# Prompt attentions in query order, with the values' high and low part as one 128-column stationary operand

## The chip, the cores and the metric

One core of a Trainium2 chip runs the whole layer as one program. TensorE (PE) multiplies, with its weight loads shown as PEld; VectorE (DVE), ScalarE (ACT) and GpSimd (POOL) work element by element; SyncE (SP) issues the DMAs. The metric is the device time of one execution in microseconds, the median of the runs.

## What is computed

One inference step of a layer: a feed-forward block, a token mixer with two groups of eight heads, an output projection, and a second feed-forward block. 1024 prompt rows and 128 sample rows pass through it. The prompt part of the mixer is what matters here:

```
q (B,Tq,H,dk), k (B,Tk,H,dk), v (B,Tk,H,dv)
s = einsum('bqhd,bkhd->bhqk', q, k) * dk ** -0.5
mask = k_pos <= q_pos                      # forgetting attention (FoX), per frame
mask = chunk(k_pos) <= chunk(q_pos)        # latent attention (MLA), chunks of 64
if decay: s = s + (lq[t] - lk[s])          # FoX: cumulative log-forget sums
p = softmax(where(mask, s, -inf))
o = einsum('bhqk,bkhd->bqhd', p, v)
o = concat([o_mla, o_fox]) @ w_out
```

Each head has 1024 queries and keys and 64 value columns; a key is 96 wide in MLA and 64 in FoX. Masked blocks are left out, so that 36 of the 64 blocks of 128 queries by 128 keys are worked on per head.

## The kernel before

The stages run one after the other, each as a block in which every engine has an instruction list of its own, in order, held together by semaphores: first feed-forward block, input projection and latents, MLA for the prompt (`mla_prompt`), the samples' attention, FoX for the prompt (`fox_prompt`), `output_projection`, second feed-forward block.

To keep fp32 accuracy at the speed of the faster format (F32R), an operand x is split into a high part hi = round(x) and a low part lo = x - hi, and a product is made of three: hi hi + hi lo + lo hi (`split_product`, L60). The high part is an ACT copy, the low part a DVE subtraction.

Both prompt attentions call `prompt_attention` (L1452), which works in key order. A chunk (L1437) is 128 keys by up to 512 queries; there are 12 per head. For each, PE makes the scores with keys on the partitions (`score`), ACT takes the exp of them into `probs`, and PE uses `probs` as the stationary operand, 128 queries at a time, against the plain fp32 values with a column of ones (L1729): 36 matmuls of 65 columns per head. The ones' column gives the sums, and `normalise` (L1624, L1626) multiplies by the reciprocal once per half head. FoX stacks its parts into fewer products (`stacked=True`): two in place of three.

Since a key-order exp cannot have a bias per query, the maxima go into the product. `preparation` of a head transposes its q and k (staged by POOL), splits them, makes a rough product of the high parts (`rough`, L1683), takes the maxima over it (L1613), turns these into a row (L1692) and appends it to the operands. It runs one head ahead, spread over the steps of the head before; the first head's runs alone, with filler matmuls on PE between the steps (`spin`, L1734). FoX has fillers in each head too (L1663).

The attentions leave their output with rows on the partitions in `acc`. `output_projection` (L2327) turns each of the nine row tiles by eight transposes (`turn`, L2424), splits it (`split_high`, `split_low`) and multiplies by the split w_out, while `Boundary` normalises finished tiles behind it. All eight pieces of w_out are loaded at the start of FoX (L2324).

Of the kernel before, what the change touches and what calls it, by code (L numbers as in the profile page):

```python
# [1431 lines left out]
NM = 32 * 3  # L1432
KROWS = NM + PT
HALVES = SEQ // HALF
HT = HALF // P

CHUNKS = [(h, t, max(h * HALF, t * P)) for h in range(HALVES) for t in range((h + 1) * HT)]  # L1437
NCH = len(CHUNKS)
LAST_OF_HALF = [max(n for n, c in enumerate(CHUNKS) if c[0] == h) for h in range(HALVES)]

PREP_AT = {0: (0, 1), 1: (2, 3)}
MAX_AT = {3: (0, 1), 4: (2, 3), 5: (4,), 6: (5,), 7: (6,), 8: (7,)}
ROWS_AT = {9: 0, 10: 1}
PREP = 4
PASS = PREP // 2 + 1
SPIN_FIRST, SPIN_STEP = 4, 8
SPIN_AT = {1: 8, 3: 7}
DOUBLES = 4
assert NCH % 2 == 0 and KROWS <= P and HALVES == 2


def prompt_attention(nc, tag, ident, ident_bf, mask_bf, spin_cols, kdim, scale, loaded, load_count, stage_head, stage_ops, v_of, o_rows, o_at, load_next, stacked=False):  # L1452
# [6 lines left out]
    with Tools(nc, tag) as k:  # L1459
        q_st = [k.sb(f"q_st{b}", [P, PT, kdim]) for b in range(2)]  # L1460
        k_st = [k.sb(f"k_st{b}", [P, PT, kdim]) for b in range(2)]
        v_st = [k.sb(f"v_st{b}", [P, PT, VD + 1]) for b in range(2)]
        qT_hi = [k.sb(f"qT_hi{b}", [KROWS, SEQ], F32R) for b in range(2)]
        kT_hi = [k.sb(f"kT_hi{b}", [KROWS, SEQ], F32R) for b in range(2)]
        kT_lo = [k.sb(f"kT_lo{b}", [KROWS, SEQ], F32R) for b in range(2)]
        if stacked:
            q_both = [k.sb(f"q_both{b}", [P, SEQ], F32R) for b in range(2)]
            k_twice = [k.sb(f"k_twice{b}", [P, SEQ], F32R) for b in range(2)]
        else:
            qT_lo = [k.sb(f"qT_lo{b}", [KROWS, SEQ], F32R) for b in range(2)]  # L1470
        zero, one = k.sb("zero", [P, 1]), k.sb("one", [P, 1])
        nmax = [k.sb(f"nmax{b}", [P, PT, PT]) for b in range(2)]
        probs = k.sb("probs", [P, 2, HALF])
        inverse = k.sb("inverse", [P, 2, HALVES, HT])
        rough = k.ps("rough", [P, SEQ])
        turn = k.ps("turn", [P, 2, HALF])
        scores = k.ps("scores", [P, 2, HALF])
        out = k.ps("out", [P, HALVES, HT, P])
        cleared = k.sem("cleared")
        filled = k.sem("filled")  # L1480
        rows_by_dve, rows_by_act, next_rows = k.sem("rows_by_dve"), k.sem("rows_by_act"), k.sem("next_rows")
        maxima_hi = k.sem("maxima_hi")
        staged = k.sem("staged")
        v_staged = k.sem("v_staged")
        prepared = k.sem("prepared")
        prep_hi = k.sem("prep_hi")
        turn_out = [k.sem(f"turn_out{n}") for n in range(2)]
        rough_ready = k.sem("rough_ready")
        max_ok = k.sem("max_ok")
        rows_ready = k.sem("rows_ready")  # L1490
        s_ready = k.sem("s_ready")
        exp_ok = k.sem("exp_ok")
        pv_ok = k.sem("pv_ok")
        inverse_ok = k.sem("inverse_ok")
        o_taken = k.sem("o_taken")
        doubled = k.sem("doubled")
        CLEARS = 8 if stacked else 4

        def prep_parts(b, r):

            cols = slice(r // 2 * HALF, r // 2 * HALF + HALF)
            if stacked:
                st, hi, lo = (q_st, qT_hi, q_both[b][64:P, cols]) if r % 2 == 0 else (k_st, kT_hi, kT_lo[b][0:64, cols])
            else:
                st, hi, lo = (q_st, qT_hi, qT_lo[b][0:kdim, cols]) if r % 2 == 0 else (k_st, kT_hi, kT_lo[b][0:kdim, cols])
            return st[b], hi[b][0:kdim, cols], lo

        with k.block() as block:
# [4 lines left out]
            @block.gpsimd  # L1513
            def _(pool):
                pool.memset(zero[:, :], 0.0).then_inc(filled, 1)
                pool.memset(one[:, :], 1.0).then_inc(filled, 1)
                for b in range(2):
                    pool.memset(nmax[b][:, :, :], 0.0).then_inc(cleared, 1)
                    pool.memset(v_st[b][:, :, VD:VD + 1], 1.0).then_inc(cleared, 1)
                    if stacked:  # L1520
                        pool.memset(q_st[b][:, :, 64:64 + PT], 0.0).then_inc(cleared, 1)
                        pool.memset(k_st[b][:, :, 64:64 + PT], 1.0).then_inc(cleared, 1)
                if stacked:
                    pool.wait_ge(filled, 2)
                    pool.wait_ge(cleared, CLEARS)
                if load_count:
                    pool.wait_ge(loaded[0], 32)
                with pool.Fori(0, PAIRS) as i:
                    for b in range(2):

                        pool.wait_ge(prepared, i * (2 * PREP) + (b + 1) * PREP)
                        stage_head(pool, i * 2 + b, q_st[b], k_st[b], staged)

                        pool.wait_ge(pv_ok, i * (2 * NCH) + (b + 1) * NCH)
                        if load_count:
                            pool.wait_ge(loaded[1], 16)
                        pool.tensor_copy(v_st[b][:, :, 0:VD], v_of(i * 2 + b)).then_inc(v_staged, 1)
                        for h in range(HALVES if stacked else 0):
                            cols = slice(h * HALF, h * HALF + HALF)
                            pool.wait_ge(prep_hi, i * (2 * PREP) + (b * PREP + 2 * h + 2))  # L1540
                            pool.tensor_tensor(k_twice[b][0:64, cols], plain(kT_hi[b][0:64, cols]), zero[0:64, :].broadcast_to([64, HALF]), ALU.add).then_inc(doubled, 1)
                            pool.tensor_copy(q_both[b][0:64, cols], plain(qT_hi[b][0:64, cols])).then_inc(doubled, 1)

            @block.scalar
            def _(act):
                def exponent(n, b, s):
                    _, _, c0 = CHUNKS[s]
                    w = HALF - c0 % HALF
                    act.wait_ge(s_ready, n * NCH + (s + 1))
                    act.activation(probs[:, s % 2, 0:w], scores[:, s % 2, 0:w], ACT.Exp).then_inc(exp_ok, 1)  # L1550

                def preparation(n, b, step):
                    for r in PREP_AT.get(step, ()):
                        _, hi, _ = prep_parts(b, r)
                        act.wait_ge(prepared, n * PREP + (2 * PREP + r + 1))
# [9 lines left out]
                def head(n, b, follows):  # L1565
                    for s in range(NCH):
                        if s + 1 < NCH:
                            exponent(n, b, s + 1)
                        elif follows:
                            exponent(n + 1, 1 - b, 0)  # L1570
# [198 lines left out]
def fox_prompt(nc, ident, ident_bf, mask_bf, spin_cols, q_decay, k_decay, rows, loaded, o_rows, load_next):  # L1769
# [11 lines left out]
    def v_of(n):  # L1781
        return rows[2][:, :, bass.ds(n * VD, VD)]
# [844 lines left out]
```

## Time and profile before

| | |
|---|---|
| median of three runs | 2565.74 us (2563.72 to 2568.56) |
| span of the profiled execution | 2561.9 us; its own time is not printed beside it |
| PE busy | 2406.9 us, 94% |
| DVE, ACT, POOL busy | 1462.4, 922.2, 791.7 us |
| mean granted PE clock | 0.972 of full speed |
| MLA, FoX, output projection | about 1107 to 1294, 1443 to 1631, 1634 to 1748 us of the span |

Busy time is the union of the records of an engine. A matmul's record is longer than the distance to the next one, since matmuls are pipelined; the cost of one in a row of them is the distance between starts. ACT's and DVE's records overlap a little as well. A time in an "idle before" column says how long the engine had stood still and which engine's instruction ended that.

### The profile page before, as it was taken

The numbers are of one execution on the slowest core, as the hardware profiler recorded it, in microseconds if no ns is written. First come the engines' busy times: TensorE is split into PE (matmuls) and PEld (weight loads), VectorE is DVE, ScalarE is ACT, GpSimd is POOL, SyncE is SP. The second block draws the span as 40 slices with busy tenths as digits, with TensorE's granted clock in tenths as the row PEclk, the third lists the DMA queues.
The fourth block names the chain that finished last, engine by engine and source line by source line (L and its number), as shares of the span: only waits on it lengthen the run. The fifth ranks groups of instructions, "written<-read, shape, count | busy, mean of one in ns | idle before, by whom it ended". The sixth has DMA issues, their size and how long they took to land. (4 is left out here: it accounts for less than half of the span.)

```text
span 2561.9 us, 43347 instructions
## 1 busy us (share of the span) xinstructions
PE 2406.9 (94%) x15501; PEld 2162.4 (84%) x15501; DVE 1462.4 (57%) x2356; ACT 922.2 (36%) x1779; POOL 791.7 (31%) x701
## 2 busy tenths in 40 slices
PE   4999999999989999899989899996999999999985
PEld 4999999998867789778866688785999999998864
DVE  7766666655587323345533455446866666655576
ACT  6322222233454112444433355434322222233443
POOL 1544443434462000011011122023444344434452
PEclk8999999999999999899999999997999999999998
DMA  4344444367665221010054400123344444456663
GB/s 152 120 146 137 159 142 142 130 202 238 189 216 181 106 70 44 25 30 0 1 201 166 149 1 0 50 83 99 101 159 142 142 148 133 145 181 222 194 211 140
DMA packets 244152, 326.40 MB, mean 127 GB/s; under 512 B 31825, under 2 KB 138449, under 8 KB 242001
## 3 DMA queue, kind: packets, MB, share of 16 engines
q1 hardware_dynamic: 244048, 325.06, 38.5%
q8 instruction: 60, 0.98, 0.2%
q14 instruction: 44, 0.35, 0.0%
HBM read 230.31 MB, written 94.69 MB: 127 GB/s over the span
## 5 line engine op out<-in xcount | busy, mean ns | idle before, releaser
L62 PE MATMUL ffn_bank<-x_hi,ffn_w_w_hi 128*128 128x256 f32 (+1 forms) x2464 | 736.7, 299 | 24.3 <-DVE x_lo L969 24.3
L63 PE MATMUL ffn_bank<-x_lo,ffn_w_w_hi 128*128 128x256 f32 (+1 forms) x2464 | 734.5, 298 | 0.0
L64 PE MATMUL ffn_bank<-x_hi,ffn_w_w_lo 128*128 128x256 f32 (+1 forms) x2464 | 734.3, 298 | 0.0
L62 PEld LDWEIGHTS ffn_bank<-x_hi,ffn_w_w_hi 128*128 128x128 f32 x2464 | 472.5, 192 | 26.7 <-DVE x_lo L969 26.7
L63 PEld LDWEIGHTS ffn_bank<-x_lo,ffn_w_w_hi 128*128 128x128 f32 x2464 | 473.0, 192 | 0.0
L64 PEld LDWEIGHTS ffn_bank<-x_hi,ffn_w_w_lo 128*128 128x128 f32 x2464 | 472.8, 192 | 0.0
L738 POOL TENSOR_TENSOR ffn_split_dn_lo<-ffn_in_dn_raw,ffn_split_dn_hi 128x512 fp32r<-128x512 f32 x176 | 251.0, 1432 | 285.1 <-ACT ffn_split_dn_hi L805 281.1
L724 POOL TENSOR_TENSOR ffn_w_w_lo<-gu_raw,ffn_w_w_hi 128x512 fp32r<-128x512 f32 x176 | 239.6, 1363 | 300.9 <-ACT ffn_w_w_hi L755 300.9
L1001 DVE TENSOR_TENSOR ffn_split_a_lo<-ffn_in_a_raw,ffn_split_a_hi 128x512 fp32r<-128x512 f32 (+2 forms) x176 | 220.7, 1271 | 170.7 <-ACT ffn_split_a_hi L807 170.6
L62 PE MATMUL ffn_bank<-ffn_split_dn_hi,ffn_split_a_hi 128*128 128x512 f32 x704 | 278.2, 395 | 18.9 <-DVE ffn_split_a_lo L1001 15.8
L724 POOL TENSOR_TENSOR ffn_w_w_lo<-ffn_w_s,ffn_w_w_hi 128x512 fp32r<-128x512 f32 x132 | 193.7, 1469 | 299.3 <-ACT ffn_w_w_hi L755 299.3
L63 PE MATMUL ffn_bank<-ffn_split_dn_lo,ffn_split_a_hi 128*128 128x512 f32 x704 | 276.1, 392 | 0.0
L64 PE MATMUL ffn_bank<-ffn_split_dn_hi,ffn_split_a_lo 128*128 128x512 f32 x704 | 275.9, 392 | 0.0
L755 ACT ACTIVATE ffn_w_w_hi<-ffn_w_s 128x512 fp32r<-128x512 f32 x132 | 83.5, 633 | 379.3 <-DVE ffn_w_s L915 300.3
L755 ACT ACTIVATE ffn_w_w_hi<-gu_raw 128x512 fp32r<-128x512 f32 x176 | 110.3, 628 | 276.3 <-PE ffn_bank L64 273.9
L805 ACT ACTIVATE ffn_split_dn_hi<-ffn_in_dn_raw 128x512 fp32r<-128x512 f32 x176 | 111.4, 633 | 272.7 <-PE ffn_bank L64 221.8
L62 PEld LDWEIGHTS ffn_bank<-ffn_split_dn_hi,ffn_split_a_hi 128*128 128x128 f32 x704 | 133.3, 189 | 54.2 <-POOL ffn_split_dn_lo L738 20.3
L960 DVE TENSOR_TENSOR ffn_w_a_st<-ffn_w_u,ffn_w_gate 128x320 f32<-128x320 f32 (+1 forms) x176 | 166.7, 986 | 0.1
L64 PEld LDWEIGHTS ffn_bank<-ffn_split_dn_hi,ffn_split_a_lo 128*128 128x128 f32 x704 | 133.3, 189 | 28.2
L63 PEld LDWEIGHTS ffn_bank<-ffn_split_dn_lo,ffn_split_a_hi 128*128 128x128 f32 x704 | 133.3, 189 | 26.9
L62 PE MATMUL ffn_bank<-in_hi,all_xT_hi 128*128 128x512 f32 (+2 forms) x360 | 131.3, 365 | 6.6 <-DVE all_xT_lo L181 6.6
L63 PE MATMUL ffn_bank<-in_lo,all_xT_hi 128*128 128x512 f32 (+2 forms) x360 | 130.8, 363 | 0.0
(401 smaller groups left out, 3948.1 us busy)
## 6 DMA issues: line engine op xcount, KB each, us to landing
gu_raw<-in_w_ffn_gu SPq DMA_DIRECT2D x88, 512.0 KB, 5.2
ffn_w_w_raw<-in_w_ffn_down SPq DMA_DIRECT2D x22, 1024.0 KB, 5.0
a_rows<-ffn_w_a_st SPq DMA_DIRECT2D x44, 512.0 KB, 2.9
t_rows<-ffn_w_w_raw SPq DMA_DIRECT2D x88, 256.0 KB, 2.4
s_rows<-ffn_w_a_st SPq DMA_DIRECT2D x88, 256.0 KB, 2.3
ffn_in_dn_raw<-in_w_ffn_down SPq DMA_DIRECT2D x88, 256.0 KB, 3.7
ffn_in_dn_raw<-t_rows SPq DMA_DIRECT2D x88, 256.0 KB, 3.4
ffn_in_a_raw<-s_rows SPq DMA_DIRECT2D x88, 256.0 KB, 3.2
```

The source lines that it names most:

```text
L62: pe.matmul(out, w_hi, x_hi, start=first, stop=False)
L63: pe.matmul(out, w_hi, x_lo, start=False, stop=False)
L64: return pe.matmul(out, w_lo, x_hi, start=False, stop=last)
L724: pool.tensor_tensor(w_lo[n][:, :, :], raw, plain(w_hi[n][:, :, :]), ALU.subtract).then_inc(w_lo_ok, 1)
L738: pool.tensor_tensor(dn_lo[e][:, :], dn_raw[r][:, :], plain(dn_hi[e][:, :]), ALU.subtract).then_inc(dn_lo_ok, 1)
L755: act.activation(w_hi[n][:, :, :], raw, ACT.Copy).then_inc(w_hi_ok, 1)
L805: act.activation(dn_hi[e][:, :], dn_raw[r][:, :], ACT.Copy).then_inc(dn_hi_ok, 1)
L960: dve.tensor_tensor(a_st[at.b][:, col:col + CW[c]], up[c][:, :], gate[c][:, :], ALU.mult).then_inc(prod_ok, 1)
L1001: dve.tensor_tensor(a_lo[e][:, c0:c1], a_raw[r][:, c0:c1], plain(a_hi[e][:, c0:c1]), ALU.subtract).then_inc(a_lo_ok, 1)
```

## The change

`prompt_attention` goes; `mla_prompt` and `fox_prompt` are written out, for all 8 heads without loops. They work in query order: a row is 128 queries by all visible keys, `ROWS` = 64 rows per attention. Scores now have queries on the partitions, so DVE takes the maximum from the scores themselves, and ACT's exp has it as bias and adds up the sums (`accum_out`). POOL multiplies the row by the reciprocal. PE transposes it in blocks of 128 (groups of up to four blocks, two PSUM buffers); ACT and DVE split the turned blocks. The values' high and low part lie side by side as a 128-column stationary operand `vv`; PE runs the turned probabilities' high part and then their low part through it, for each half of 512 queries. The output has the product with the values' high part on partitions 0 to 63 and that with the low part on 64 to 127; ACT copies the latter and DVE adds the halves. The preparation of the next head is now only the transposes and splits of q and k, at rows t = 1 to 4.

The output is left turned, so that `output_projection` transposes only the samples' tile. FoX's decay goes through two transposes and small DMAs into the operands' rows. Two pieces of w_out are loaded at the start of FoX, six after the last q and k transposes. The fillers are gone. The core of the diff, MLA's lists (FoX's are the same but for the operands, with `double` on POOL for the second copies of the high parts):

```diff
-def prompt_attention(nc, tag, ident, ident_bf, mask_bf, spin_cols, kdim, scale, loaded, load_count, stage_head, stage_ops, v_of, o_rows, o_at, load_next, stacked=False):
...
+PREP_STEP = {1: 0, 2: 1, 3: 2, 4: 3}
+PV_LATE = {0: (0, 1), 1: (2, 3), 2: (4, 5), 3: (6, 7)}
+PV_EARLY = {6: (0, 1), 7: (2, 3)}
+V_STEP, LATE_OUT_STEP, EARLY_OUT_STEP = 3, 4, 0
+NP_ROWS = 3
+LEAD = 2
...
+            @block.tensor
...
+                def score(g):
...
+                    if g >= LEAD:
+                        pe.wait_ge(exped, g - LEAD + 1)
+                    for c0 in range(0, cols, HALF):
...
+                        last = split_product(pe, scores[:, g % 2, at], qT_hi[b][0:QW, t * P:t * P + P], qT_lo[b][0:QW, t * P:t * P + P],
+                                             kT_hi[b][0:QW, at], kT_lo[b][0:QW, at], True, not diagonal)
+                    last = pe.matmul(scores[:, g % 2, cols - P:cols], ident_bf[:, :], mask_bf, start=False, stop=True)
+                    last.then_inc(scored, 1)
...
+                def flip_row(g):
+                    pe.wait_ge(normed, g + 1)
+                    for x, k0, k1 in groups_of(g):
+                        if x >= 2:
+                            pe.wait_ge(pt_lo, x - 1)
+                        for c in range(k0, k1):
+                            last = pe.transpose(flip[:, x % 2, (c - k0) * P:(c - k0) * P + P], p[:, g % NP_ROWS, c * P:c * P + P], ident[:, :])
+                        last.then_inc(flipped, 1)
...
+                def values(n, h, pieces):
...
+                        pe.matmul(dst, vv[b][:, c, :], high, start=(c == 0), stop=False)
+                        last = pe.matmul(dst, vv[b][:, c, :], low, start=False, stop=(c == HT * (h + 1) - 1))
...
+                for g in range(-LEAD, ROWS):
+                    n, t = divmod(g, PT)
+                    if g + LEAD < ROWS:
+                        score(g + LEAD)
+                    if g >= 0:
+                        flip_row(g)
+                        if n + 1 < H and t in PREP_STEP:
+                            prep(n + 1, PREP_STEP[t])
+                        if n and t in PV_LATE:
+                            values(n - 1, 1, PV_LATE[t])
+                        if t in PV_EARLY:
+                            values(n, 0, PV_EARLY[t])
+                values(H - 1, 1, range(PT))
...
+            @block.scalar
...
+                    act.activation(p[:, g % NP_ROWS, 0:cols], scores[:, g % 2, 0:cols], ACT.Exp, bias=nmax[:, g:g + 1], accum_out=total[:, g:g + 1]).then_inc(exped, 1)
...
+                for g in range(-LEAD, ROWS):
+                    n, t = divmod(g, PT)
+                    if g >= 0:
+                        weights_high(g)
+                    if g + LEAD < ROWS:
+                        exponent(g + LEAD)
+                    if g >= 0:
+                        if n + 1 < H and t in PREP_STEP:
+                            high(n + 1, PREP_STEP[t])
+                        if t == V_STEP:
+                            v_high(n)
+                        if n and t == EARLY_OUT_STEP:
+                            take_low(n - 1, 0)
+                        if n and t == LATE_OUT_STEP:
+                            take_low(n - 1, 1)
...
+            @block.vector
...
+                for g in range(-LEAD, ROWS):
+                    n, t = divmod(g, PT)
+                    if g + LEAD < ROWS:
+                        maximum(g + LEAD)
+                    if g >= 0:
+                        weights_low(g)
+                        if n + 1 < H and t in PREP_STEP:
+                            low(n + 1, PREP_STEP[t])
+                        if n and t == EARLY_OUT_STEP:
+                            take(n - 1, 0)
+                        if n and t == LATE_OUT_STEP:
+                            take(n - 1, 1)
+                    if g + LEAD < ROWS:
+                        invert(g + LEAD)
...
             @block.gpsimd
...
+                    pool.tensor_scalar(row, row, inverse[:, g:g + 1], None, ALU.mult).then_inc(normed, 1)
...
+                for g in range(-LEAD, ROWS):
+                    n, t = divmod(g, PT)
+                    if g + LEAD < ROWS:
+                        normalise(g + LEAD)
...
-                turn(0)
-                turn(1)
+                turn_sample()
...
-                    if t + 2 < TT:
-                        turn(t + 2)
```

## Rows read from the trace of the kernel before

**Rows 1.** Page, its first line: span and instructions of the profiled execution.

```profile
span 2561.9 us, 43347 instructions
```

**Rows 2.** Stages: length, busy us (instructions) per engine, PE clock, DMA share, GB/s.

```profile
1107.00:1132.00 25.00, 22.20 (x161) 17.03 (x161) 11.68 (x16) 11.59 (x16) 6.63 (x17) 0.89 0.26 76
1132.00:1294.00 162.00, 161.57 (x1220) 139.47 (x1220) 77.83 (x130) 69.16 (x137) 12.06 (x21) 1.00 0.00 1
1296.00:1443.00 147.00, 134.83 (x1140) 98.47 (x1140) 62.33 (x165) 49.62 (x91) 20.56 (x68) 0.97 0.54 196
1443.00:1468.00 25.00, 20.95 (x155) 15.80 (x156) 11.85 (x16) 10.62 (x16) 8.00 (x28) 0.93 0.44 171
1468.00:1631.00 163.00, 158.45 (x1222) 133.25 (x1219) 78.81 (x130) 85.02 (x165) 34.84 (x70) 1.00 0.00 1
...
1638.00:1748.00 110.00, 109.78 (x535) 91.84 (x535) 51.62 (x92) 39.03 (x84) 25.03 (x8) 1.00 0.25 86
```

**Rows 3.** Waits, 1132 to 1294: who for whom, us in total, times, longest.

```profile
ACT mla_probs L1550 <- PE mla_scores L1711: 53.5, 62, 1.5
```

**Rows 4.** Instructions on a tile: ns min/median/max, first and last start; value matmuls, both attentions.

```profile
L1729 PE MATMUL mla_out<-mla_v_st,mla_probs x576: 220/275/324, 1132.0 to 1293.3; 128*128 128x65 f32 x192
...
L1729 PE MATMUL fox_out<-fox_v_st,fox_probs x576: 220/275/324, 1468.4 to 1630.5; 128*128 128x65 f32 x192
```

**Rows 5.** Order of time, PE, MLA: start, us, instruction; one 512-column score chunk.

```profile
1185.81 0.47 PE L62 MATMUL mla_scores<-mla_qT_hi,mla_kT_hi 104*128 104x512 f32 x1
1186.12 0.39 PE L63 MATMUL mla_scores<-mla_qT_lo,mla_kT_hi 104*128 104x512 f32 x1
1186.35 0.40 PE L64 MATMUL mla_scores<-mla_qT_hi,mla_kT_lo 104*128 104x512 f32 x1
```

**Rows 6.** Order of time, PE, sample stage: eight transposes of probabilities, and the next.

```profile
1365.79 1.09 PE L2211 MATMUL dec_pT_ps<-all_ident,dec_p_sb 128*128 128x128 f32 x8
1366.72 0.38 PE L2215 MATMUL dec_scores<-all_ident,dec_p_sb 128*16 128x128 f32 x2
```

**Rows 7.** Instructions by line: MLA's maxima over 128 to 1024 keys; exp; its table load.

```profile
L1613 DVE TENSOR_REDUCE mla_nmax<-mla_rough x64: 291/754/1225, 1116.9 to 1274.0; 128x1 f32<-128x128 f32 x8, 128x1 f32<-128x256 f32 x8, 128x1 f32<-128x384 f32 x8, 128x1 f32<-128x512 f32 x8
...
L1550 ACT ACTIVATE mla_probs<-mla_scores x96: 278/544/600, 1131.1 to 1292.8; 128x512 f32<-128x512 f32 x48, 128x384 f32<-128x384 f32 x16, 128x256 f32<-128x256 f32 x16, 128x128 f32<-128x128 f32 x16
...
L1550 ACT ACT_TABLE_LOAD  x1: 1283/1283/1283, 1129.8 to 1129.8; - x1
```

**Rows 8.** Order of time, sample stage: a maximum, its exp with bias pointer and accumulator.

```profile
1376.42 0.71 DVE L2103 TENSOR_REDUCE dec_nmax<-dec_scores 128x1 f32<-128x528 f32 x1 [1.16 <-PE dec_scores L2202]
...
1377.16 0.70 ACT L2071 ACTIVATE dec_p_sb<-dec_scores,dec_nmax 128x528 f32<-128x528 f32 x1 [5.16 <-DVE dec_nmax L2103]
1377.76 0.19 ACT L2071 ACTIVATION_READ_ACCUMULATOR dec_p_sb<-dec_scores,dec_nmax 128x1 f32 x1
```

**Rows 9.** Order of time, MLA: one q copy on ACT, two low parts on DVE.

```profile
1195.34 0.59 ACT L1559 ACTIVATE mla_qT_hi<-mla_turn 96x512 fp32r<-96x512 f32 x1
...
1195.96 0.69 DVE L1609 SCALAR_TENSOR_TENSOR mla_qT_lo<-mla_turn,mla_qT_hi 96x512 fp32r<-96x512 f32 x1 [0.96 <-ACT mla_qT_hi L1559]
1196.57 0.68 DVE L1609 SCALAR_TENSOR_TENSOR mla_kT_lo<-mla_turn,mla_kT_hi 96x512 fp32r<-96x512 f32 x1
```

**Rows 10.** Groups by shape, POOL: count | busy us, mean ns | idle before.

```profile
L724 POOL TENSOR_TENSOR ffn_w_w_lo<-gu_raw,ffn_w_w_hi 128x512 fp32r<-128x512 f32 x176 | 239.6, 1363 | 300.9 <-ACT ffn_w_w_hi L755 300.9
...
L1537 POOL COPY mla_v_st<-up_rows_kv_rows 128x512 f32 x8 | 4.9, 616 | 129.4 <-PE mla_out L1729 129.4
```

**Rows 11.** Order of time, PE, output projection: its start, and one group of transposes.

```profile
1634.38 1.94 PE L2424 MATMUL outp_flip<-all_ident,all_acc 128*128 128x128 f32 x8 [3.65 <-PEq L34]
...
1638.48 0.47 PE L62 MATMUL outp_prod<-outp_hi,outp_xT_hi 128*128 128x512 f32 x1
...
1649.97 1.04 PE L2424 MATMUL outp_flip<-all_ident,all_acc 128*128 128x128 f32 x8
1650.76 0.49 PE L62 MATMUL outp_prod<-outp_hi,outp_xT_hi 128*128 128x512 f32 x1
```

More of the change, by code:

```diff
@@ L1448 @@
-DOUBLES = 4
-assert NCH % 2 == 0 and KROWS <= P and HALVES == 2
-def prompt_attention(nc, tag, ident, ident_bf, mask_bf, spin_cols, kdim, scale, loaded, load_count, stage_head, stage_ops, v_of, o_rows, o_at, load_next, stacked=False):
[L1459 to L1499, printed above, removed]
-            cols = slice(r // 2 * HALF, r // 2 * HALF + HALF)
[L1502 to L1506, printed above, removed]
@@ new lines, with groups_through, groups_of @@
+ROWS = H * PT
+GROUPS = [(t, k0, min(k0 + HT, t + 1)) for t in range(PT) for k0 in range(0, t + 1, HT)]
+NG = len(GROUPS)
+PREP = 4
+PREP_STEP = {1: 0, 2: 1, 3: 2, 4: 3}
[4 more added lines that the diff above has]
+LEAD = 2
+def groups_through(g):
+    n, t = divmod(g, PT)
+    return n * NG + sum(1 for a, _, _ in GROUPS if a <= t)
+def groups_of(g):
+    n, t = divmod(g, PT)
+    return [(n * NG + x, k0, k1) for x, (a, k0, k1) in enumerate(GROUPS) if a == t]
@@ new lines, in _, with low, key_low, maximum @@
+            @block.vector
+            def _(dve):
+                def low(n, r):
+                    src, hi, lo, factor = part(n, r)
+                    dve.wait_ge(hi_ok, PREP * n + r + 1)
+                    dve.scalar_tensor_tensor(lo, src, factor, plain(hi), ALU.mult, ALU.subtract).then_inc(lo_ok, 1)
+                def key_low(hf):
+                    cols = slice(hf * HALF, hf * HALF + HALF)
+                    dve.wait_ge(key_hi, hf + 1)
+                    dve.tensor_tensor(kT_lo[0][NOPE:QW, cols], key_bank(hf), plain(kT_hi[0][NOPE:QW, cols]), ALU.subtract).then_inc(key_lo, 1)
+                def maximum(g):
+                    n, t = divmod(g, PT)
+                    dve.wait_ge(scored, g + 1)
+                    dve.tensor_reduce(nmax[:, g:g + 1], scores[:, g % 2, 0:(t + 1) * P], axis=AX.X, op=ALU.max, negate=True).then_inc(maxed, 1)
+                def weights_low(g):
+                    hi, lo, cols = weights(g)
+                    for x, k0, k1 in groups_of(g):
+                        dve.wait_ge(pt_hi, x + 1)
+                        dve.tensor_tensor(lo[:, k0:k1, cols], flip[:, x % 2, 0:(k1 - k0) * P].rearrange("p (k n) -> p k n", n=P), plain(hi[:, k0:k1, cols]), ALU.subtract).then_inc(pt_lo, 1)
+                def take(n, h):
+                    dve.wait_ge(low_out, 2 * n + h + 1)
+                    dve.tensor_tensor(acc[n % 2 * VD:n % 2 * VD + VD, h * HT:h * HT + HT, n // 2 * P:n // 2 * P + P], out_of[h][0:VD, :].rearrange("p (t n) -> p t n", n=P),
+                                      low_rows[:, :].rearrange("p (t n) -> p t n", n=P), ALU.add).then_inc(o_taken, 1)
+                def invert(g):
+                    dve.wait_ge(exped, g + 1)
+                    dve.reciprocal(inverse[:, g:g + 1], total[:, g:g + 1]).then_inc(inverted, 1)
+                low(0, 0)
+                low(0, 1)
+                key_low(0)
+                low(0, 2)
+                low(0, 3)
+                key_low(1)
+                for g in range(-LEAD, ROWS):
+                    n, t = divmod(g, PT)
+                    if g + LEAD < ROWS:
[10 more added lines that the diff above has]
+                        invert(g + LEAD)
+                for h in range(HALVES):
+                    take(H - 1, h)
@@ L1523, in _ @@
[L1523 to L1542, printed above, removed]
```

699 lines of the change are left out of this document (435 added, 264 removed).

## The prediction

> **What bounds the kernel now.** I read the table of stages first, then the waits inside the two attention stages, then single instructions. The span is 2561.9 us [rows 1], 3.8 under the 2565.74 us median of the runs shown; I make the sum as a difference in that one execution and put it on the median. The change touches three stages only: the prompt's latent attention (called MLA), its forgetting attention (FoX) and the output projection. In both attentions TensorE (PE) is busy nearly throughout once the heads run, 161.57 of 162 us and 158.45 of 163 [rows 2], and ACT waits for scores, not the other way round [rows 3]. A head takes (1293.3 - 1132.0) / 8 = 20.2 us in MLA and (1630.5 - 1468.4) / 8 = 20.3 in FoX [rows 4]. But ahead of each there are 25 us (1107 to 1132, 1443 to 1468) in which one head is prepared with nothing behind it [rows 2]. The output projection is bound by PE, 109.78 of 110 us [rows 2].
>
> **The change, part by part.** *PE per head.* The score columns stay 4608 per product, three products in MLA and two in FoX. Removed: the rough pass for the maxima, the transposes of the maxima, the 36 value matmuls in plain fp32, and FoX's filler matmuls. Added: 36 transposes of probabilities and 24 value matmuls over 2 x 4608 columns. Matmuls of 512 columns follow each other at 0.23 us, the first after another kind at 0.31 [rows 5]; a transpose of probabilities costs (1366.72 - 1365.79) / 8 = 0.116 [rows 6]. MLA: scores 27 x 0.23 + 8 x 0.08 + 8 masks at about 0.05 (an estimate, a quarter of a 512) = 7.3; 36 x 0.116 = 4.2; 16 q and k transposes 1.9; values 18 x 0.23 plus switches 4.5. Sum **17.9**; FoX, with nine 512-column matmuls fewer, **15.8**. If PE stayed the bound this would be 2.3 and 4.5 us better per head.
>
> *The path I think takes over.* The order on DVE is: maximum of row g+2, low part of the turned row g, perhaps q/k low part and output addition, and last the reciprocal of row g+2, which waits for that row's exp on ACT. So the next maximum is not issued until ACT has done the previous exp: maximum, exp, ACT's q/k copy, DVE's q/k low part, output addition, reciprocal run in series, once per 128-query row. Prices, with k tiles of 128 keys in a row: the maximum M(k) runs from 0.291 to 1.225 us [rows 7], so 0.291 + 0.133(k-1). The exp is to have a pointer as bias and an accumulator. The stage in between has just that: 0.70 for 528 columns and an accumulator read until 1377.95, together 0.79 [rows 8]; with the slope of (0.600 - 0.278) / 3 = 0.107 per tile [rows 7], E(k) = 0.455 + 0.107(k-1). A hand-over is 0.03 (DVE ends 1377.13, ACT starts 1377.16) [rows 8]. A 512-column ACT copy is 0.59, of which 0.10 overlaps what went before (the accumulator read starts 0.10 before the exp's end [rows 8]); the DVE low part after it takes 0.69, and two of these follow at 0.61 [rows 9]. The reciprocal adds some 0.05 behind other DVE work, 0.16 behind a wait.
>
> The eight rows of a head, t = 0 to 7, each with M and E of row t+2:
> t=0 has the output halves' ACT copy and DVE addition: 0.56 + 0.67 + 0.49 + 0.03 + 0.69 + 0.05 = 2.49.
> t=1, 2, 3 have a q/k copy and low part, 1.21 together: 0.69 + 0.78 + 1.21 + 0.05 = 2.73, then 2.97 and 3.21.
> t=4 has both, the second addition at 0.61: 1.09 + 1.10 + 1.21 + 0.61 + 0.05 = 4.06.
> t=5 has neither: 1.22 + 1.20 + 0.16 = 2.59.
> t=6 and 7 have the short next rows (k = 1, 2); there the split of the turned row ends last. t=6: the second ACT copy is out at about 0.9, DVE's low part of its 384 columns 0.56, reciprocal and hand-overs 0.3: 1.75. t=7: PE has two PSUM buffers for transposes and may refill the second only when row 6's low part has been read, so that it is through at about 0.75; then 0.2 to the copy, 0.6 for it, 0.85 for the low parts: 2.4.
> Sum **22.2** per head. PE's share of the same steps (1.8 to 2.8) fits under each but the last two, so FoX gains only about 0.1: 22.1. GpSimd (POOL) normalises the rows off this path if it costs no more than its copy, 0.616 for 512 and hence about 1.1 us for 1024 [rows 10]; the trace has no multiply by a per-row scalar there. The other end is its two-input instruction, 1.363 for 512, about 2.6 for 1024. I take the copy, which also streams one input, and keep the other as a rival.
>
> *Ahead and behind.* The long preparation goes: no fills, no rough pass. What is left in MLA: six groups of four transposes, which I let run at 1.2 GHz since PE stands idle ahead of them (the whole preparation is at 0.89 now [rows 2]), 6 x 4 x 0.232 = 5.6; a copy and a low part 1.3; two leading rows (M + E + 0.16) 2.0; start 0.5; exp's table load 1.3 [rows 7]: 10.7. In FoX the table is there, but the decay rows go by way of two transposes, two copies and DMAs: I take 10 (no row for these DMAs' landing; 9 to 13). Behind the last head: 16 value matmuls, 13 x 0.23 = 3.0, then copy and addition 1.3: 4.6 with hand-overs, against 1.2 now. The last head prepares no next one, but at t=1 to 3 PE (2.5 with the values) then ends last: about 18.7; the first adds no older output, -1.8.
> MLA after: 10.7 + 7 x 22.2 + 18.7 - 1.8 + 4.6 = 187.6; before: 25 + 161.3 + 1.2 = 187.5. **+0.1**.
> FoX after: 10 + 7 x 22.1 + 18.7 - 1.8 + 4.6 = 186.2; before 25.3 + 162.1 + 1.2 = 188.6. **-2.4**.
>
> *Output projection.* The attentions now leave their output turned, so seven groups of eight transposes leave PE's product loop (the samples' own group moves to the start): 7 x (1650.76 - 1649.97 = 0.79) plus the slower first matmul behind each, 0.08: -6.1. At the start the split no longer waits for a transpose: now 1634.38 to 1638.48 is 4.1 us [rows 11]; two copies, a weight copy and three low parts in a chain are 2.6: -1.5. **-7.6**. Six of the eight loads of w_out move behind the last q/k transposes of FoX, more than a head (22 us) before the end; the core moves about nothing then, 1 GB/s [rows 2], so I cost this at nothing; were it uncovered, the split would wait for up to 3 MB.
> The decay's own DMAs wait on SP for a finished head; only the w_out loads are queued behind them, and each has a head's time.
> Sum: +0.1 - 2.4 - 7.6 = -9.9; **2556 us**.
>
> **The rivals.**
> *PE stays the bound.* If DVE's and ACT's steps overlap more than a strict series, a head tends to 17.9 and 15.8 plus switches and waits, say 19.5 and 18.5. For it: DVE's own sum per head (maxima 6.1, low parts about 6.3, q/k 2.6, additions 1.3, reciprocals about 1) is 17.3. Against: the reciprocal closes each round. 7.5 x (2.7 + 3.6) = -47: 2509; halfway 2532.
> *POOL's normalising comes last, and the kernel ends slower.* At 2.6 us for a 1024 row it exceeds the steps t=6 (1.75) that lie between a row's reciprocal and its transposes; it decides from about 1.8 us for 1024 columns. Rows 6 and 7 of a head then hold up PE and with it ACT's copies by about 0.5 and 1.3: up to 16 x 1.8 = +29, 2585. The Trainium skill, GPSIMD Engine Reference, 4.1 Engine selection, calls one-input work there roughly line-rate; by it the sum stays 2556.
> *Hand-overs cost more than 0.03.* At 0.10 more, with about 4.5 per step and 128 steps, +58: 2614. Against: most waits in this trace end within 0.05.
> *The PE clock falls.* With FoX's filler matmuls gone PE is idle a quarter of the time, and a third of its work is transposes. If it stood at 1.2 GHz throughout, PE would need 35.8 and 31.6 per head: 8 x (13.6 + 9.5) = +185, 2741. Against: the sample stage, where PE is busy 134.83 of 147 us, much of it with transposes, holds 0.97 [rows 2]. The Trainium skill, TensorE: Matmul & The Clock Gate, Part 4, holds that transposes do not count as busy the way matmuls do; this would speak for the fall, and rows 2 speak against it.
> *It does not do what it says*: the two passes could cost more than two (a new 128-column operand for each, as for the scores, whose loads lie under the 0.23 us spacing [rows 5]); I allow 1 us per head, inside the forecast's range.
>
> **How the numbers follow.** About 0.2% (5 us) is what a measurement of this kernel can tell from no change. Forecast, 2556 with its own range 2540 to 2573 (1 us per head either way): 0.46, of which 0.29 faster, 0.13 same, 0.04 slower. PE-bound: 0.20, faster. POOL: 0.17, nearly all slower (0.02 same). Hand-overs: 0.09, slower. Clock: 0.04, slower. The rest, 0.04, I divide: 0.01 faster, 0.01 same, 0.02 slower. Faster 0.50, same 0.16, slower 0.34. The range of 2520 to 2595 leaves out the better part of the PE-bound case, most of the hand-over case and the clock: 2 in 10.
>
> **What would show it.** In the trace after: 22 us between the same row of two heads; DVE's waits naming ACT's exp (at the reciprocal) and q/k copies, not PE; PE busy about 80% in MLA and 72% in FoX at a clock of 1.00; the time from a stage's first instruction to its first value matmul not above 15 us; no transposes between the products of the output projection. It is wrong if PE has no gaps in a head (first rival), if PE waits for POOL (second), if POOL's 1024-column multiply takes over 1.8 us, or if the clock falls under 0.9 in either attention.

## The result and the profile after

The changed kernel takes 2623.04 us (median of four runs, 2620.78 to 2626.50), the kernel before beside it 2565.91: a ratio of 1.0228, 95% interval 1.0213 to 1.0242, or **57.1 us slower**. The forecast was 2556 us, 9.9 faster. First the stages of the profiled execution (span 2619.0 us): the heads of MLA, the heads of FoX, the output projection. Columns are as in [rows 2].

```profile
1116.00:1306.00 190.00, 156.09 (x907) 129.69 (x908) 123.75 (x261) 119.77 (x268) 120.58 (x72) 0.90 0.00 1
...
1472.00:1688.00 216.00, 150.62 (x815) 120.92 (x816) 124.45 (x261) 119.96 (x268) 136.12 (x99) 0.82 0.05 19
1698.00:1806.00 108.00, 107.22 (x483) 88.98 (x484) 65.85 (x94) 41.65 (x87) 25.77 (x8) 0.96 0.25 88
```

Three things differ from [rows 2]: the heads of both attentions take longer (190 and 216 us against 162 and 163), PE is no longer busy throughout, and its granted clock has gone from 1.00 to 0.90 and 0.82. From a stage's first instruction to the last output addition MLA takes 1107.14 to 1313.26, 206.1 us (187.5 before in the prediction's sum, +18.6), FoX 1462.33 to 1695.30, 233.0 us (188.6 before in that sum, +44.4). From the output projection's first instruction to the transposes behind its last product it is 107.7 against 113.4 us, -5.6. These three make the 57 us.

Who waits for whom, MLA between 1116 and 1306, then FoX between 1472 and 1688 (us in total, times, longest; `flip` are the transposes of the probabilities, `turn` the buffer of the first value products):

```profile
PE mla_flip L1561 <- POOL mla_p L1727: 27.7, 17, 3.3
...
PE fox_flip L1870 <- POOL fox_p L2032: 34.8, 21, 3.4
DVE fox_nmax L1981 <- PE fox_scores L1862: 25.2, 8, 3.9
PE fox_turn L1887 <- issue: 16.7, 7, 2.7
```

PE waits for POOL's normalising about twice a head, for 3.3 and 3.4 us at most. In FoX its first value matmul waits besides, for "issue", that is for something the profile doesn't name. Groups by shape on POOL tell the price of the normalising (busy us, mean ns of one):

```profile
L2032 POOL TENSOR_SCALAR fox_p<-fox_p,fox_inverse 128x1024 f32<-128x1024 f32 x8 | 22.7, 2843 | 0.0
L1727 POOL TENSOR_SCALAR mla_p<-mla_p,mla_inverse 128x512 f32<-128x512 f32 x8 | 12.5, 1564 | 9.7 <-DVE mla_inverse L1696 9.7
L1727 POOL TENSOR_SCALAR mla_p<-mla_p,mla_inverse 128x128 f32<-128x128 f32 x8 | 4.8, 602 | 2.5 <-DVE mla_inverse L1696 2.5
```

That is 0.28 us and 0.32 more for every 128 columns: 2.84 us for a full row, where the forecast had 1.1 and, as its other end, 2.6.

**Where in a head.** The start of DVE's maximum marks a round, so the distance from the maximum over k tiles to the next is step t = k - 3 of the forecast (k = 1 and 2 are t = 6 and 7). Medians, read in order of time. Those of t=6 and 7 count the two rows that lead the stage as well; over the seven heads that have a next one, t=6 is 0.1 higher in MLA, and in the runs below up to 0.2 higher in either attention.

| us | t=0 | 1 | 2 | 3 | 4 | 5 | **6** | 7 | sum |
|---|---|---|---|---|---|---|---|---|---|
| forecast, MLA | 2.49 | 2.73 | 2.97 | 3.21 | 4.06 | 2.59 | **1.75** | 2.40 | 22.2 |
| after, MLA | 2.58 | 2.69 | 2.93 | 3.15 | 4.01 | 2.55 | **3.94** | 2.45 | 24.3 |
| after, FoX | 2.59 | 2.79 | 2.91 | 3.26 | 4.01 | 2.55 | **6.79** | 3.01 | 27.9 |

Six steps agree within 0.1 us, t=7 does in MLA. Nearly all of the attentions' error is one step, t=6, and what of it reaches t=7 in FoX: 2.2 us a head in MLA and 5.0 + 0.6 in FoX, 8 x 7.8 = 62 us, against a miss of 67.

That step in order of time, MLA (start, us, instruction, idle time before and what ended it):

```profile
1227.76 0.23 PE L1552 MATMUL mla_scores<-all_mask_bf,all_ident_bf 128*128 128x128 bf16 x1
...
1228.73 5.97 POOL L1727 TENSOR_SCALAR mla_p<-mla_p,mla_inverse 128x896 f32<-128x896 f32 x3 [0.78 <-DVE mla_inverse L1696]
...
1229.67 1.01 DVE L1687 TENSOR_TENSOR mla_late_lo<-mla_flip,mla_late_hi 128x512 fp32r<-128x512 f32 x2
...
1231.11 0.27 DVE L1681 TENSOR_REDUCE mla_nmax<-mla_scores 128x1 f32<-128x128 f32 x1
1231.31 1.35 PE L1561 MATMUL mla_flip<-all_ident,mla_p 128*128 128x128 f32 x7 [3.32 <-POOL mla_p L1727]
...
1232.30 0.78 PE L1578 MATMUL mla_turn<-mla_early,mla_vv 128*128 128x512 f32 x1
...
1232.88 0.63 PE L1579 MATMUL mla_turn<-mla_early,mla_vv 128*128 128x512 f32 x1
...
1233.30 0.52 PE L1578 MATMUL mla_turn<-mla_early,mla_vv 128*128 128x384 f32 x1
...
1234.95 0.42 DVE L1681 TENSOR_REDUCE mla_nmax<-mla_scores 128x1 f32<-128x256 f32 x1 [1.05 <-PE mla_scores L1552]
```

The POOL line is three rows one after another, of 896, 1024 and 128 columns; the first is done at 1228.73 + 2.52 = 1231.25. PE, idle since 1228.0, starts row 6's transposes right then. But the buffer that the first of them go into comes free only when DVE has split the first half of row 5, in the two instructions that begin at 1229.67: even with POOL at no price PE would have stood idle for some 2 us. Behind the idle time PE runs at the lower of its two levels, 1.2 GHz. The granted clock is 0.50 between 1232.2 and 1234.9:

```profile
1232.20:1234.90 2.70, 2.70 (x12) 2.41 (x11) 1.22 (x3) 1.29 (x4) 2.50 (x2) 0.50 0.01 3
```

The two value matmuls of 512 columns are followed after 0.58 and 0.42 us; at a clock of 1.00 such distances are 0.31 and 0.23 [rows 5]. Transposes, value matmuls and scores follow one another there, and DVE's next maximum waits for the last of them.

### The profile page after: what moved, and what is told of

Its sections match the earlier page's. It is cut to its first block and busy times, and to the rows that moved or that the text cites. A ratio compares the mean times of both kernels' runs of the same rounds, so it can differ in the third digit from the quotient of the medians.

```text
span 2619.0 us, 41318 instructions
## 1 busy us (share of the span) xinstructions
PE 2367.1 (90%) x14523; PEld 2119.7 (81%) x14523; DVE 1557.2 (59%) x2614; ACT 1000.1 (38%) x2013; POOL 990.8 (38%) x743
## 5 line engine op out<-in xcount | busy, mean ns | idle before, releaser
L62 PE MATMUL ffn_bank<-ffn_split_dn_hi,ffn_split_a_hi 128*128 128x512 f32 x704 | 277.6, 394 | 19.3 <-DVE ffn_split_a_lo L1001 16.0
L1727 POOL TENSOR_SCALAR mla_p<-mla_p,mla_inverse 128x128 f32<-128x128 f32 (+3 forms) x64 | 110.2, 1723 | 69.8 <-DVE mla_inverse L1696 69.6
```

The source lines that it names most:

```text
L62: pe.matmul(out, w_hi, x_hi, start=first, stop=False)
L1727: pool.tensor_scalar(row, row, inverse[:, g:g + 1], None, ALU.mult).then_inc(normed, 1)
```

## The experiments

Differences are to the kernel before in the same set of runs (its medians were 2562.3 to 2565.9).

**e1: POOL's price.** POOL copies each row onto itself, so the normalising is left out.

```diff
-pool.tensor_scalar(row, row, inverse[:, g:g + 1], None, ALU.mult).then_inc(normed, 1)
+pool.tensor_copy(row, row).then_inc(normed, 1)
```

> In both attentions GpSimd (POOL) copies a row of probabilities onto itself instead of multiplying it by its reciprocal total; the normalising is thereby left out, every instruction, wait and order of the change is kept. This is the price that the forecast had taken (0.616 us for 512 columns, about 1.1 for 1024) in place of the measured 2.84 for 1024. Theory 'POOL's multiply comes last': the steps t=6 and t=7 of a head return to about 1.75 and 2.4 us, a head to about 22.2, PE's waits for POOL go, the clock goes back above 0.95, and the time is the forecast's, 2550 to 2570. Rival 'the clock falls by itself', because FoX's filler matmuls are gone and PE idles a quarter of the time: the clock in FoX stays under 0.87 and the time over 2590. Rival 'FoX's own POOL work' (doubling of q and k, low part of v): MLA returns to 22.2 per head, FoX stays above 24.5, time 2575 to 2590.

Measured: 2596.28 us, ratio 1.0126 (1.0109 to 1.0143), +34.0 instead of +57.1. The copy takes 1.04 us for 1024 columns, as assumed, and t=6 falls to 2.71 in MLA and 4.94 in FoX, not to 1.75. So the price is 23 us of the loss. Both rivals may hold part of the rest: the clock is 0.93 and, in FoX, 0.86, and FoX's step stays longer than MLA's. Besides, PE still waits 19.5 us in MLA (7 times) for DVE's split of row 5. FoX's step, POOL in order of time and the matmul that waits:

```profile
1560.92 1.04 POOL L2032 COPY fox_p<-fox_p 128x1024 f32<-128x1024 f32 x1 [1.56 <-DVE fox_inverse L1996]
...
1561.92 1.27 POOL L2036 TENSOR_TENSOR fox_v_vv<-fox_x_rows,fox_v_vv 128x512 fp32r<-128x512 f32 x1
...
1563.29 0.77 PE L1887 MATMUL fox_turn<-fox_early_hi,fox_v_vv 128*128 128x512 f32 x1 [1.40 <-DVE fox_late_lo L1987]
```

The matmul starts 0.1 behind the end of POOL's low part of v (1561.92 + 1.27 = 1563.19), although the profile names DVE, whose work came last of those that it saw.

**e5, e9: v's low part in FoX.** `if g >= 0 and t == V_STEP + 2:` becomes `t == V_STEP`, that is t=3, with a wait of POOL for its own result; e5 with the copy, e9 with the multiply.

> As the run with the copy (normalising left out), and in FoX the low part of v is made on POOL at t=3 instead of t=5, so that it no longer stands behind row 7's copy when the first value matmul (t=6) needs it. In the run with the copy, the step t=6 takes 2.71 us in MLA and 4.94 in FoX, t=7 2.40 and 3.01. Theory 'FoX's extra is v's low part on POOL': PE's wait of 1.4 us ahead of the first value matmul goes and with it the work behind it, t=6 and t=7 of FoX together fall by 1.4 to 2, a head to about 24.3, the time by 11 to 16 to 2580 to 2585. Rival 'that wait is DVE's low part of the turned row, as the trace names it': no change, 2592 to 2600.

> The change as it is, computing everything, with one thing moved: in FoX the low part of v is made on POOL at t=3 and not at t=5 behind two rows' multiplies (5.34 us). Theory 'POOL's order in FoX costs as much as its multiply': FoX's t=6 falls from 6.79 us towards MLA's 3.94 and t=7 from 3.01 to 2.45, so about 3 us per head, 24 in all: 2596 to 2603. Rival 'the two multiplies themselves are last, and v's low part stands in their shadow': 2615 to 2625.

Measured: e5 2573.47 us, ratio 1.0038 (1.0023 to 1.0052), +9.0; e9 2597.77, ratio 1.0130 (1.0113 to 1.0147), +33.7. In FoX t=6 falls from 4.94 to 2.73 and from 6.79 to 4.11. So the place of v's low part costs 23 to 25 us with either price. e5 gained more than expected: FoX's head fell by 2.6 us and not by 1.4 to 2, since the work behind the wait moves up too, and MLA's, where nothing was changed, by 0.2. The rivals are out, and the releaser printed in e1 was the wrong one.

**e6, e4: PE's idle time filled.** In e6, on top of e5, ahead of row 6's transposes (written here without the last head's own wait; the same in FoX with its own tiles):

```diff
+pe.wait_ge(lo_ok, PREP * (n + 2))
+for _ in range(12):
+    pe.matmul(turn[:, :], qT_hi[n % 2][0:QW, 0:P], kT_hi[n % 2][0:QW, 0:HALF], start=True, stop=True)
 pe.wait_ge(normed, g + 1)
```

> As the run with copy and early low part of v (normalising left out), and at t=6 of every head, where PE stands idle for 3 us ahead of the transposes of row 6, PE does twelve matmuls of 512 columns whose result is overwritten (12 x 0.23 = 2.8 us). Theory 'what is left of t=6 is PE at 1.2 GHz behind that idle time': the clock stays above 0.95, t=6 falls to the forecast's 1.75 to 2.0 in both attentions, a head to 22.1 to 22.4, the time to 2550 to 2568, which is the forecast's. Rival 'the chain of transposes, copy and low part is longer than forecast at either clock': clock up, time within 6 us of the run without the filling, or more.

> The change as it is, and while PE waits for POOL in front of row 6's transposes it does eight matmuls of 512 columns whose result is overwritten (in FoX eight more ahead of the first value matmul of the head). POOL's work and every wait stay; only PE's idleness is taken away. Theory 'POOL's multiply comes last': the wait itself sets the time, the clock rises towards 1 but the time stays within 10 us of 2623, 2613 to 2630. Rival 'the fallen clock is the cost': the clock shares of 0.90 and 0.82 mean about 4.8 us of a head at half clock in MLA and 9.8 in FoX, so up to 2.4 and 4.9 us of PE's work per head, and the time falls by 30 to 58, 2565 to 2593.

Measured: e6 2561.81 us, ratio 0.9991 (0.9981 to 1.0001), -2.6; t=6 is 2.07 and 2.04, a head 22.2 and 22.4. The windows of e5 and e6 (MLA then FoX of each):

```profile
1113.00:1300.00 187.00, 154.24 (x934) 129.26 (x933) 126.09 (x265) 122.03 (x274) 53.45 (x72) 0.94 0.01 2
1460.00:1660.00 200.00, 153.70 (x864) 125.88 (x863) 135.02 (x278) 129.71 (x287) 68.31 (x97) 0.88 0.05 17
```

```profile
1113.00:1300.00 187.00, 171.50 (x1047) 141.00 (x1045) 128.47 (x272) 124.34 (x279) 55.36 (x76) 0.98 0.02 7
1460.00:1660.00 200.00, 170.79 (x996) 136.78 (x997) 137.64 (x284) 131.68 (x291) 68.07 (x97) 0.98 0.08 28
```

With 96 matmuls more in each attention that compute nothing, the rest is done 11.7 us sooner, at a clock of 0.98. With POOL at the copy's price, v early and the clock up the forecast's machine stands: 22.2 and 22.4 a head against its 22.2 and 22.1.

The same shows inside e5, without any filling. Two of MLA's seven heads that have a next one keep a clock of 1.00, five fall to 0.50 for 3.1 to 3.4 us. Here are t=6 and 7 of the fourth head, which fell, and of the fifth, which did not; PE had been idle for 2.80 and 2.99 us ahead of their transposes:

```profile
1198.94:1204.11 5.17, 5.17 (x29) 4.70 (x26) 3.29 (x9) 2.98 (x8) 1.34 (x2) 0.67 0.00 0
1222.35:1226.45 4.10, 3.96 (x29) 3.33 (x27) 3.10 (x10) 2.92 (x9) 1.34 (x2) 1.00 0.01 2
```

In the two heads at 1.00, t=6 and 7 take 1.83 and 2.26 us (forecast 1.75 and 2.40); in the five others the two together take 5.2 to 5.6 in place of 4.1. So the fallen clock is a cost by itself. What keeps it up in two heads is not shown.

e4 (eight matmuls, in the changed kernel as it is) took 2626.71 us, ratio 1.0253 (1.0236 to 1.0270), +64.4. The time is where the theory 'POOL's multiply comes last' put it, but the run decides nothing: its matmuls stand behind a wait for DVE's split of row 5 (15.4 us in 7 times, MLA), so they begin where PE has been idle already. The clock only came to 0.92 and 0.91, and MLA's t=6 grew from 3.94 to 5.15.

**e12, e13: the form of the multiply.** In e12 MLA multiplies by the constant 0.5 (normalising left out there), and FoX uses the form that e13 uses in both attentions, on top of e9:

```diff
+pool.tensor_tensor(row, row, inverse[:, g:g + 1].to_broadcast([P, (t + 1) * P]), ALU.mult).then_inc(normed, 1)
```

> A look at the price of POOL's instruction by its form, with every wait and order of the change kept. In MLA the row is multiplied by the constant 0.5 in place of the reciprocal read from a 128 x 1 column (normalising left out there); in FoX the multiply is a two-input one, the reciprocal's column repeated along the row as the second input. Measured so far for 1024 columns: 2.84 us with the factor from a column, 1.04 for a copy. Theory 'it is the column that is read as a factor': the constant costs about 1.1, the two-input form about 2.6 (1.363 for 512 elsewhere). Rival 'any arithmetic with a factor on POOL costs so much': the constant 2.5 to 2.84.

> The change with v's low part early in FoX and the normalising done as a two-input multiply, the reciprocal's column repeated along the row: 1.89 us for 1024 columns in place of 2.84, and everything is computed. Without the price changed the time was 2597.8, with a copy of 1.04 us (normalising left out) 2573.5. Theory 'POOL's price sets t=6 from about 1.8 us for 1024 columns on', as the forecast put it: 1.89 is just there, so nearly all of the 24 us come back, 2573 to 2580. Rival 'every microsecond of POOL counts in t=6': in proportion to the price, 24 x 0.95 / 1.80 = 13 us less, 2582 to 2588.

e12 was run once, for these rows alone (groups by shape):

```profile
L1727 POOL TENSOR_SCALAR mla_p<-mla_p 128x1024 f32<-128x1024 f32 x8 | 22.2, 2771 | 0.8
...
L2032 POOL TENSOR_TENSOR fox_p<-fox_p,fox_inverse 128x1024 f32<-128x1024 f32 x8 | 15.2, 1894 | 6.5 <-DVE fox_inverse L1996 6.5
```

The constant is nearly as dear as the column, 2.77 us, so the first theory falls and the rival's figure (2.5 to 2.84) is right. But the two-input form with a repeated column is cheaper by a third, so "any arithmetic with a factor" is too wide. It is this form of instruction that is dear. Nor is every two-input form cheap. In the kernel before, POOL adds two whole tiles of this size in place:

```profile
L215 POOL TENSOR_TENSOR all_acc<-all_acc,outp_exit_resid 128x1024 f32<-128x1024 f32 x9 | 28.4, 3152 | 123.3 <-DVE all_acc L205 123.3
```

e13 runs the cheaper form. Measured, e13: 2578.07 us, ratio 1.0054 (1.0037 to 1.0071), +14.6, where e9 had +33.7. At 1.89 us 19 of the 25 us that the copy gives (e9 to e5) are back, more than the 13 of a gain in proportion, so the first theory holds roughly: t=6 is 2.36, 2.89 and 3.95 in MLA and 2.73, 2.77 and 4.11 in FoX for 1.04, 1.89 and 2.84 us. Between 1.89 and 2.84 us each microsecond counts for 1.1 in MLA and 1.4 in FoX. MLA's 2.36 is e5's; e1, with the same instructions there, had 2.71: the clock fell in six of its seven heads, in e5 in five.

**e2, e3, e10, e7, e8, e11: who ties DVE and ACT.** Everything is computed in these. e2 lets the exp of a row run three rows ahead of its transposes, not two, which gives POOL one step more (LEAD 3, NP_ROWS 4, score banks still two). e3 adds to it that the reciprocal stands behind the next maximum. e10 adds both parts of v at t=0; e7 adds the order below on ACT, the exp last in a step; e8 adds filling to e7. e11 is e9 with that order alone.

```diff
 weights_high(g)
-exponent(g + LEAD)
 high(n + 1, PREP_STEP[t])
 ...
 take_low(n - 1, 1)
+exponent(g + LEAD)
```

> Computes everything; POOL's multiply keeps its price, but has one more step's time: the exp of a row runs three rows ahead of its transposes instead of two, with four buffers of probabilities instead of three (sized by the longest row that each holds, so that they fit); the score banks stay two. POOL's sum per head, 13.8 us in MLA and 17.5 in FoX, then lies beside 22.2. Theory 'POOL's multiply comes last, because two rows' lead leave it less than 2.84 us': PE's waits for POOL go, clock above 0.95, 2550 to 2570, near the run with the copy. Rival 'POOL's throughput' (its sum with hand-overs fills a head) or 'the clock by itself': 2590 or more.

> As the run with three rows' lead, and the reciprocal of a row is issued on VectorE (DVE) only behind the maximum of the next row, so that DVE no longer stands waiting for that row's exp on ACT. Theory 'DVE and ACT work in series because of the reciprocal': a head falls from 22.2 towards PE's own 17.9 in MLA and 15.8 in FoX, at least to halfway, 2509 to 2535. If the series is not what sets a head's time: within 5 us of the run with three rows' lead alone.

> The faster kernel of the last set with one part undone: the exp stands again ahead of the copies in ACT's order (three rows' lead, the late reciprocal and the early v remain). Theory 'ACT's q/k copy behind the exp ties DVE and ACT into a series': the time goes back to 2615 less FoX's wait for v, 2590 to 2600, that is some 50 us more than with the exp last. Rival 'the early v and the lead made that gain': within 10 us of 2544.

> Computes everything. Three rows' lead and the late reciprocal as before; v's two parts are made at t=0; and on ACT the exp of a row is issued last in a step, behind the copy of the turned row, of q or k and of the output's low half. In the run with the late reciprocal alone DVE still waited 0.8 to 1.1 us in each of the steps t=1 to 4 for ACT's q/k copy, which stands behind the exp. Theory 'it is this copy, not the reciprocal, that ties DVE and ACT into a series': the steps t=0 to 4 lose 0.8 to 1 us each, 4 to 5 us per head, and FoX's step t=6 its wait for v: 2615 - 18 - 16 x 4 to 5 = 2517 to 2535. Rival 'the round closes elsewhere, PE at 1.2 GHz and the split of the turned rows set the time': only FoX's wait goes, 2590 to 2600.

> As the run with the exp last, and PE does four matmuls at t=5 and eight at t=6 (512 columns each, overwritten later) where it stood idle for 0.9 and 2.0 us ahead of the transposes. Theory 'PE's fallen clock lengthens the steps behind its idle time': clock above 0.95 and 1 to 1.5 us per head less than without, 16 to 24 us. Rival 'PE has room there': within 6 us, or slower by the filling itself where the idle time is gone.

> The change with v's low part early in FoX and the exp last in ACT's order, but with two rows' lead and the reciprocal at the end of DVE's step, as the change has it. Theory 'there are two ties, the q/k copy behind the exp and the reciprocal behind the exp, and with one of them left DVE still waits in every step': within 12 us of the run with the early v alone, on either side. Rival 'the reciprocal never was a tie': most of the 50 us come without the late reciprocal, 2545 to 2565.

| run | us | ratio to before (95%) | difference | us per head, MLA, FoX |
|---|---|---|---|---|
| e2 lead 3 | 2609.62 | 1.0182 (1.0165 to 1.0199) | +47.3 | 23.8, 27.2 |
| e3 and reciprocal late | 2614.81 | 1.0201 (1.0184 to 1.0218) | +52.5 | 23.7, 27.2 |
| e10 and v at t=0 | 2590.13 | 1.0098 (1.0078 to 1.0119) | +26.1 | 24.0, 24.3 |
| e7 and exp last | **2544.05** | 0.9920 (0.9904 to 0.9937) | -20.4 | 20.3, 21.2 |
| e8 and filling | 2562.64 | 0.9987 (0.9971 to 1.0004) | -1.8 | 22.2, 20.9 |
| e11 e9 and exp last | 2576.36 | 1.0050 (1.0033 to 1.0066) | +12.3 | 23.0, 23.0 |

e2 took PE's waits for POOL away in MLA, and little came of it: what ends PE's idle time there now is DVE's split of the row before, and in FoX v's low part. MLA between 1120 and 1290, FoX between 1470 and 1660, e2:

```profile
PE mla_flip L1562 <- DVE mla_late_lo L1688: 20.6, 14, 2.3
...
PEld fox_turn L1888 <- issue: 18.5, 7, 2.6
```

So e2's theory (2550 to 2570 us) fails: it gained 10 us. e3 was expected to free DVE and did not. Its waits, MLA between 1120 and 1290, then the same wait in e7:

```profile
DVE mla_qT_lo L1672 <- ACT mla_qT_hi L1609: 14.2, 14, 1.0
DVE mla_kT_lo L1672 <- ACT mla_kT_hi L1609: 13.2, 14, 1.0
```

```profile
DVE mla_qT_lo L1672 <- ACT mla_qT_hi L1609: 0.6, 1, 0.6
```

In e3 DVE doesn't stand at the reciprocal, but in the same round it waits for ACT's q or k copy, which is queued behind the exp. With the exp last that wait is gone, and e7 is 46 us faster than e10, as expected. e11 shows that the order on ACT alone, with the reciprocal still closing the step, gives 21 us, between the two theories. The reciprocal alone moved gave nothing (e3), the order alone 21 (e11 against e9), the order with the reciprocal moved 46 (e7 against e10). How much of the other 25 is the reciprocal's is not shown, since e7 has three rows' lead too and no run has the lead and the order without the late reciprocal. Part is POOL's: in MLA between 1120 and 1290 PE waits for it for 24.0 us in e11 (17 times) and for 0.2 in e7 (once). DVE's waits at the reciprocal are 8.7 us in e11 there and 0.9 in e7.

e8 says nothing on the clock: its four matmuls at t=5 wait for the last q/k low part (9.9 us in 7 times, MLA) ahead of transposes that were ready. t=5 and 6 of MLA grow from 1.67 and 2.31 to 2.78 and 3.17 (with three rows' lead the maximum over k tiles opens step t = k - 4). Its runs lie between 2553 and 2568 us.

**e14: the best of both**, e7 with the two-input multiply.

> The fastest kernel so far (three rows' lead, late reciprocal, early v, exp last; 2544.05) with the two-input multiply on POOL. In that kernel PE waited 19.3 us for POOL in FoX between 1460 and 1630 and 0.2 in MLA. Theory 'POOL's price is what is left there': FoX loses these waits, 12 to 20 us, 2524 to 2534. Rival 'the waits are filled by something else' (DVE's split of the turned rows, as in MLA): less than 6 us.

Measured: 2534.50 us, ratio 0.9878 (0.9861 to 0.9894), -29.0, everything computed. That is 8.6 less than e7 by the differences, short of the first theory's 12 to 20 and above the rival's 6, so each has a part. FoX's waits for POOL (19.3 us in e7) are gone, and DVE's split of the turned rows, 1.0 us there in e7, stands in for most of them:

```profile
PE fox_flip L1871 <- DVE fox_late_lo L1988: 13.9, 15, 1.6
```

## Why the prediction was wrong

- **Which series bounds a head: right.** DVE and ACT in series, steps t=0 to 5 within 0.1 us, maxima 0.27 to 1.21 and exps 0.36 to 1.12 us as priced, and PE with gaps. e6 reaches 22.2 and 22.4 a head. What closes the round was told in half: the prediction names the reciprocal, but with it moved (e3) the q/k low part, which waits for a copy behind the exp, closes the round as before (e7, e11).
- **POOL's normalising: the step that failed first.** "I take the copy, which also streams one input, and keep the other as a rival": the price was 2.84 us, outside both ends (1.1 and 2.6), because both came from other forms of instruction. The upper end was drawn out from a row of 512 columns, although the trace of before has a two-input instruction with 1024, at 3.15 us (the L215 row under e12); with that row as the end, 2.84 would have lain inside. Price: 23 us (e1), 25 with v early (e5 against e9). The Trainium skill, GPSIMD Engine Reference, 4.1 Engine selection, which calls one-input work there roughly line-rate, holds for the copy (1.04 us for 1024 columns, where ACT's exp takes 1.12) and not for the multiply by a factor (2.84; by a constant 2.77).
- **The POOL rival: right in place and near in its threshold, mis-sized.** It named rows 6 and 7 of a head, 1.8 us as the point (e13: at 1.89 most of the loss is back), and +29. Its +29 was meant from the forecast, and so 23 for the price is near; what it left out is below.
- **FoX's v: left out.** The forecast put FoX 0.1 below MLA per head. The v's low part stands at t=5 behind two rows on POOL and is needed at t=6; this queue was not walked through. 25 us (e9).
- **The clock: right sign, wrong mechanism.** As a rival it had the whole stage at 1.2 GHz, +185, with chance 0.04. In fact it fell only behind some 3 us of idle PE once a head, and there, in t=6 and 7, PE is on the path: 12 us (e6 against e5). "PE's share of the same steps (1.8 to 2.8) fits under each but the last two" saw the two steps, and priced them at 2.4 GHz. Whether the many transposes have a part in it stays open: e6 has the same transposes at 0.98, but more matmuls beside them.
- **Ahead: near.** MLA's maximum of t=0 starts 8.9 us into the stage (1116.08) and FoX's 9.7 (1472.03), for 10.7 and 10.
- **Output projection: right in sign.** -5.6 for -7.6. The start is 2.7 us, first instruction to first product, as forecast (2.6); the rest, where the transposes went, gave back 4.2 and not 6.1. The clock behind the first products is 0.98 (1702 to 1806), where it was 1.00; the 0.96 above takes in the stage's start, which [rows 2] leaves out.

Of the prediction's own signs of being wrong three came: PE waits for POOL, the 1024-column multiply takes over 1.8 us, and the clock is under 0.9 in FoX.

In sum: 57.1 measured. Taken away one after another, the price is 23, the place of v's low part 25 and the clock 12. The clock has a share in the first two as well, since it rises with each: 0.90 and 0.82 in the change, 0.93 and 0.86 in e1, 0.94 and 0.88 in e5, 0.98 in e6. What e6 leaves, -2.6, is 7 above the forecast's -9.9. Of this 2 are the output projection, and the rest, not separated, lies in the ends of the stages and 0.1 to 0.3 us a head.

## What to carry to other kernels

When work is moved to an engine, price it from a row of the same form of instruction and the same size. Where there is none, look through every row of that engine, and let the range reach to the dearest. Then walk that engine's queue in order through the one step where its longest pieces meet the shortest time, with everything else that is queued behind them. A wait that is taken away shows its worth only when no second wait holds the same round: here the reciprocal moved alone gave nothing (e3) and POOL's extra step 10 us (e2), while the q/k copy and v's low part still stood.

## What the hardware showed unexpectedly

- POOL, fp32 in place, 128 partitions, 1024 columns: copy 1.04 us, two-input multiply with the second input repeated from a column 1.89, multiply by a column's factor 2.84, by a constant 2.77. The two-input form is cheaper than the one-input form with a factor only with that repeated column: with two whole tiles an addition takes 3.15 (L215, before). Elsewhere in this kernel a two-input subtraction with a rounded output takes 1.363 for 512 columns [rows 10], against 1.042 for 512 here (e12).
- Matmuls with no use, put where PE stood idle, made the kernel 11.7 us faster (e6 against e5); the same behind a wait, where PE had been idle already, gained nothing (e4), and where PE had work ready they cost 18.6 us (e8 against e7).
- With the same instructions and nearly the same idle time ahead of them (2.80 and 2.99 us), PE's granted clock fell to 0.50 in one head of e5 and stayed at 1.00 in the next: 1.1 us for the two steps behind.
